# Conv mixer: input projection by token tiles with all channels, and the sample state prepared earlier

**Trace summary.** One profiled execution on the slowest core, in us unless ns is written; L12 is line 12 of the kernel. 1 busy time (PEld: TensorE's weight loads), 2 busy tenths in 40 slices (PEclk: granted clock), 3 DMA queues, 4 the chain that ended last, 5 costly groups with the idle time before them and its releaser, 6 DMA issues.

```text
span 4784.2 us, 83138 instructions; the slowest of 8 cores (4766.7 to 4784.2 us)
## 1 busy us (share of the span) xinstructions
PE 4566.8 (95%) x30378; PEld 2721.8 (57%) x30378; DVE 1715.3 (36%) x2958; ACT 1208.1 (25%) x2354; POOL 625.5 (13%) x1098
## 2 busy tenths in 40 slices
PE   7987999999999999998999968999999998999999
PEld 5554656555555455554656545665665654656564
DVE  2245333364232442325232334232633235232522
ACT  2123222232221331224221223121322224221421
POOL 2111111011010110102111101010110112010210
PEclk9999999999999999999999989999999999999999
DMA  8467727366363553533557365553562637536261
GB/s 161 88 101 135 129 49 143 58 101 109 56 108 61 104 94 60 94 62 65 99 123 125 57 124 93 96 103 70 102 114 55 122 56 118 92 60 111 48 104 49
DMA packets 297525, 442.65 MB, mean 93 GB/s; under 512 B 160735, under 2 KB 205983, under 8 KB 297118
## 3 DMA queue, kind: packets, MB, share of 16 engines
q0 software_dynamic: 87696, 319.79, 39.9%
q1 hardware_dynamic: 209438, 117.55, 11.6%
HBM read 705.68 MB, written 18.60 MB: 151 GB/s over the span
## 4 chain that ended last, share of the span: by engine, by line
PE 87%; DMA 3%; DVE 3%; issue 3%; ACT 2%; SPq 1%; POOL 0%; DVEq 0%; ACTq 0%; POOLq 0%
PE ps L1610 27%; PE ps L1593 26%; PE ps L1598 26%; PE ps L1693 4%; PE ps L1711 1%; PE ps L1701 1%; DMA big<-xg 1%; DMA big<-wst 1%; PE ps L1643 1%; PE ps L1648 1%; DMA xg<-big 1%; DVE big L1983 1%; PE ps L1660 1%; ACT big L1814 1%; DVE big L1970 1%
## 5 line engine op out<-in xcount | busy, mean ns | idle before, releaser
L1610 PE MATMUL ps<-big 128*128 128x512 bf16 (+1 forms) x6800 | 1465.2, 383 | 51.2 <-ACT big L1859 29.3
L1593 PE MATMUL ps<-big 128*128 128x384 bf16 (+4 forms) x8544 | 1441.2, 312 | 4.5 <-DMA big<-big 3.9
L1598 PE MATMUL ps<-big 128*128 128x384 bf16 (+4 forms) x8544 | 1439.5, 312 | 0.1
L1936 DVE TENSOR_TENSOR big<-ps,big 128x384 bf16<-128x384 f32 (+4 forms) x1068 | 555.4, 520 | 1863.6 <-PE ps L1598 1851.3
L1610 PEld LDWEIGHTS ps<-big 128*128 128x128 bf16 (+1 forms) x6800 | 647.3, 99 | 826.0 <-issue 90.5
L1593 PEld LDWEIGHTS ps<-big 128*128 128x128 bf16 x8544 | 832.7, 98 | 436.7 <-issue 9.2
L1598 PEld LDWEIGHTS ps<-big 128*128 128x128 bf16 x8544 | 833.5, 98 | 432.7 <-issue 3.0
L1797 ACT ACTIVATE big<-ps 128x384 f32<-128x384 f32 (+4 forms) x1068 | 491.3, 460 | 1917.3 <-PE ps L1593 1915.0
L2276 POOL DMA_DIRECT2D big<-wst x608 | 326.8, 544 | 2428.8 <-PE ps L1598 2006.4
L2280 POOL TENSOR_TENSOR big<-big 128x1 f32<-128x1 f32 x425 | 280.6, 661 | 1521.9 <-DVE big L1943 762.7
L1803 ACT ACTIVATE big<-ps 128x1024 bf16<-128x1024 f32 x192 | 196.1, 1022 | 607.2 <-PE ps L1610 604.4
(11 more groups left out here) (164 smaller groups left out, 1494.6 us busy)
## 6 DMA issues: line engine op xcount, KB each, us to landing
big<-wst POOLq DMA_DIRECT2D x608, 512.0 KB, 9.3
big<-gains SPq DMA_DIRECT2D x52, 512.0 KB, 6.3
big<-xg SPq DMA_DIRECT2D x48, 284.0 KB, 7.4
big<-xp SPq DMA_DIRECT2D x16, 512.0 KB, 5.6
yp<-big SPq DMA_DIRECT2D x16, 512.0 KB, 2.9
big<-xg SPq DMA_DIRECT2D x16, 283.0 KB, 9.4
xg<-big SPq DMA_DIRECT2D x32, 96.0 KB, 3.3
big<-xgs SPq DMA_DIRECT2D x12, 256.0 KB, 6.5
```

What stands on the lines that cost most here:

```text
L1593: m = e.matmul(psb(b)[:, 0:n], lhsT=gv[:, kc, jj * 128:(jj + 1) * 128], rhs=xn[:, kc, nt.sl], start=(kc == 0), stop=(kc == 7))
L1598: m = e.matmul(psb(b + 1)[:, 0:n], lhsT=uv[:, kc, jj * 128:(jj + 1) * 128], rhs=xn[:, kc, nt.sl], start=(kc == 0), stop=(kc == 7))
L1610: m = e.matmul(dst, lhsT=lhs[:, kc, t.sl], rhs=wv[:, k2, hf * 512:(hf + 1) * 512], start=(kc == 0), stop=(kc == nk - 1))
L1936: e.tensor_tensor(out=gb[:, j, nt.sl], in0=psb(b + 1)[:, 0:n], in1=sg[x_][:, 0:n], op=ALU.mult).then_inc(*up(('gb', u)))
```

**Timings so far.**

| | us |
|---|---|
| median of 3 runs | 4787.99 (4783.64 to 4788.47) |
| the profiled execution, its time | 4785.73 |
| its span, slowest core | 4784.2 |
| TensorE busy in it | 4566.8 (95%) |
| VectorE busy | 1715.3 (36%) |
| ScalarE busy | 1208.1 (25%) |
| GpSimd busy | 625.5 (13%) |

**Computes.**

```python
def conformer_conv(x, buf, w_in, conv_w, conv_b, ln_g, ln_b, w_out):
    a = x @ w_in                                          # (B, L, 2D)
    glu = a[..., :D_MODEL] * jax.nn.sigmoid(a[..., D_MODEL:])
    ext = jnp.concatenate([buf.astype(glu.dtype), glu], axis=1)   # (B, 30+L, D)
    c = depthwise_conv(ext, conv_w) + conv_b
    c = jax.nn.silu(layernorm(c, ln_g, ln_b))
    return c @ w_out, ext[:, -(CONV_A_WIDTH - 1):]
```

**Change tried.** The units now go by token tile: for each tile all eight channel blocks, with a `gstore` after the fourth and the eighth. The eight weight slots of the projection are all loaded before the borrowed ones, and none is free before the last tile; the four convolution tables are built in a row after the first tile. The windows are loaded in the order tile by tile, both halves, and the convolutions run the same way: tile 0 and half of tile 1 between the units, tiles 2 and 3 whole, behind the first rows of the output projection. The float buffers go from six slots to four, reused by every second convolution tile. The samples' state (load, doubling, store to DRAM) and the zeros ahead of the first window move from the mixer to a generator that runs during the first FFN, in two halves through a temporary tile.

```diff
@@ load_order @@
-                    for hf in range(2):
-                        for q in (2 * hf, 2 * hf + 1):
-                            cast(('ai', q, 0), ('in', 'a_w_in', q * 256))
-                            cast(('ai', q, 1), ('in', 'a_w_in', D + q * 256))
-                        if hf == 0:
-                            lend(('W', 0))
-                            lend(('W', 1))
-                            for i in range(2):
-                                lend(('CS', i))
-                            for i in range(4):
-                                lend(('F', i))
-                    lend(('W', 2))
-                    lend(('W', 3))
-                    lend(('H', 0))
-                    lend(('H', 1))
-                    for kb in range(4):
-                        cast(('ao', kb), ('row', 'a_w_out', kb))
+                    for q in range(4):
+                        cast(('ai', q, 0), ('in', 'a_w_in', q * 256))
+                        cast(('ai', q, 1), ('in', 'a_w_in', D + q * 256))
+                    for i in range(4):
+                        lend(('W', i))
+                    lend(('CS', 0))
+                    lend(('CS', 1))
+                    lend(('F', 0))
+                    lend(('F', 1))
+                    cast(('ao', 0), ('row', 'a_w_out', 0))
+                    cast(('ao', 1), ('row', 'a_w_out', 1))
+                    lend(('F', 2))
+                    lend(('F', 3))
+                    cast(('ao', 2), ('row', 'a_w_out', 2))
+                    cast(('ao', 3), ('row', 'a_w_out', 3))
@@ mixer_a @@
-        if smp:
-            put('sast', ('sast', 0), region[0])
-            put('zero30', ('zero30', 0))
-            put('xg0', ('xg0', 0), ('zero30', 0))
-        for i in range(NXB - 1 if smp else NXB):
+        for i in range(NXB):
             put('xrzero', ('xrzero', g, i), i, region[0])
             xrfree[i] = (('xrzero', g, i),)
-        items = [(ct, hf) for hf in range(2) for ct in range(NCT)]
+        items = [(ct, hf) for ct in range(NCT) for hf in range(2)]
...
         def fhalf(ct, hf):
             if ct == 's':
-                return fh[1] + (hf * 4 * NS,)
-            if hf == 0:
-                return fh[ct] + (0,)
-            if ct == 3:
-                return fh[0] + (0,)
-            return fx[ct % 2] + (0,)
+                return fh[0] + (hf * 4 * NS,)
+            return fh[2 * (ct % 2) + hf] + (0,)
...
         def conv(ct, cl):
             for c in cl:
-                if c == 4 and ct in (2, 3):
-                    ln_need(0)
-                elif c == 0 and ct == 's':
-                    ln_need(1)
+                if ct in (2, 3):
+                    ln_need(ct - 2)
+                elif ct == 's':
+                    ln_need(2)
                 conv_c(ct, c)
 
-        C1 = (4, 6)
-        mix = {(0, 2): [None, (0, [0]), None, (0, [2])],
-               (1, 0): [(1, [0]), (1, [2]), (2, [0]), (2, [2])],
-               (1, 1): [(3, [0]), (3, [2]), (0, [4]), (0, [6])]}
+        mix = {(1, 3): (0, [0]), (1, 4): (0, [2]), (1, 7): (0, [4]), (2, 0): (0, [6]), (2, 5): (1, [0]), (2, 6): (1, [2])}
         MODE.chain = 'all'
-        for hf, qs in enumerate(((0, 1), (2, 3))):
-            for nt in nts:
-                mx = list(mix.get((hf, nt.idx), ()))
-                for q in qs:
-                    for jj in range(2):
-                        unit(q, jj, nt)
-                        m_ = mx.pop(0) if mx else None
-                        if m_:
-                            conv(*m_)
-                    if nt.idx == 2:
-                        w_free([(g, 'ai', q, 0), (g, 'ai', q, 1)], done['u'])
-                ev = ('gst%d' % gk[0], g, hf, nt.idx)
-                put('gstore', ev, done['glu'], g, hf, nt, gk[0])
...
+        for nt in nts:
+            for q in range(4):
+                for jj in range(2):
+                    c = 2 * q + jj
+                    unit(q, jj, nt)
+                    if c % 4 == 3:
+                        hf = c // 4
+                        ev = ('gst%d' % gk[0], g, hf, nt.idx)
+                        put('gstore', ev, done['glu'], g, hf, nt, gk[0])
+                        gsfree[gk[0]] = (ev,)
+                        stored[nt.idx, hf] = ev
+                        if nt.idx == 2:
+                            haloed[hf] = ev
+                        gk[0] ^= 1
+                        xr_pump()
+                    if jj == 1 and nt.idx == 2:
+                        if q == 1:
+                            row_gains(3, 4)
+                        if q == 2:
+                            open_second()
                         w_free([(g, 'ai', q, 0), (g, 'ai', q, 1)], done['u'])
+                    if (nt.idx, c) in mix:
+                        conv(*mix[nt.idx, c])
+            if nt.idx == 0:
+                open_first()
...
-        conv(1, C1)
+        ALL = range(0, 8, 2)
+        conv(1, (4, 6))
         outp(taus[0:2], False)
-        conv(2, C1)
-        conv(3, [4])
+        conv(2, ALL)
         outp(taus[2:3], False)
-        conv(3, [6])
+        conv(3, ALL)
         outp(taus[3:4], False)
         if smp:
-            conv('s', range(0, 8, 2))
+            conv('s', ALL)
@@ setup_gen, which runs in the first FFN @@
+        put('zero30', ('zero30', 0))
+        put('xg0', ('xg0', 0), ('zero30', 0))
+        for hf in range(2):
+            while not pools['tmp']:
+                yield None
+            k, f = take('tmp')
+            put('sast', ('sast%d' % hf, 0), hf, k, f)
+            yield 8.0
+            put('sast2', ('sast2', hf), ('sast%d' % hf, 0), k)
+            put('xgs0', ('xgsin%d' % hf, 0), ('sast2', hf), hf, k)
+            give('tmp', k, ('xgsin%d' % hf, 0))
+            yield 3.0
```

More of the change, by code:

```diff
@@ L657, in xr_load @@
                     return False
-                src = (stored['xgs0'], stored['xgs1'])
+                src = (('xgsin0', 0), ('xgsin1', 0), stored['xgs1'])
             else:
                 ns = range(max(0, ct * CT - 30) // 384, (ct * CT + CT - 1) // 384 + 1)
-                if any((n, hf) not in stored for n in ns) or (b == NXB - 1 and smp and 'sast' not in stored):
+                if any((n, hf) not in stored for n in ns):
                     return False
@@ L694, in mixer_a @@
         gk = [0]
-        wslot, fh, fx, cs = [], [], [], []
+        wslot, fh, cs = [], [], []
         csfree = [(), ()]
@@ L702, in open_w, with open_first @@
             put('wtab', ('wtab', g, i), i, s, f)
-        def open_early():
-            open_w(0)
-            open_w(1)
+        def open_first():
+            for i in range(4):
+                open_w(i)
             for i in range(2):
@@ L710, in open_early, with open_second @@
                 csfree[i] = f
-            for i in range(4):
+            for i in range(2):
                 fh.append(lent((g, 'F', i)))
[L714 to L718, removed]
+        def open_second():
+            for i in range(2, 4):
+                fh.append(lent((g, 'F', i)))
         held_f = {}
@@ L873, in outp @@
             region[0] = (ev,)
-        conv(1, C1)
+        ALL = range(0, 8, 2)
+        conv(1, (4, 6))
         outp(taus[0:2], False)
-        conv(2, C1)
-        conv(3, [4])
+        conv(2, ALL)
         outp(taus[2:3], False)
-        conv(3, [6])
+        conv(3, ALL)
         outp(taus[3:4], False)
         if smp:
-            conv('s', range(0, 8, 2))
-        for i in (2, 3) + ((0, 1) if smp else ()):
+            conv('s', ALL)
+        for i in range(4):
             w_free([(g, 'W', i)], wconv[i])
@@ L893, in mixer_a @@
         for i in range(2):
-            w_free([(g, 'H', i)], done['silu'], done['conv'])
             w_free([(g, 'CS', i)], *csfree[i])
@@ L1533, in build_program @@
         xrs = [A.at(o + i * XRB, [2, 4, 512], BF16) for i in range(NXB)]
-        sast = A.at(o + 3 * XRB, [8, 480], BF16)
         o += NXB * XRB
@@ L1554, in build_program, with sast @@
         assert o <= G0 + GSZ, (o - G0, GSZ)
+        def sast(x_):
+            return tmp[x_][:, 0:960].bitcast(BF16).rearrange("p (c t) -> p c t", c=4)
         def slot(s, shape, dt=BF16):
@@ L2004, in vector_program @@
                 elif k == 'sast2':
-                    _, ev, ld = st
+                    _, ev, ld, x_ = st
                     e.wait_ge(*at(ld))
-                    e.tensor_scalar(out=sast, in0=sast, scalar1=2.0, scalar2=None, op0=ALU.mult).then_inc(*up(ev))
+                    e.tensor_scalar(out=sast(x_), in0=sast(x_), scalar1=2.0, scalar2=None, op0=ALU.mult).then_inc(*up(ev))
                 elif k == 'aglu':
@@ L2286, in gpsimd_program @@
                 elif k == 'sast':
-                    _, ev, f = st
+                    _, ev, hf, x_, f = st
                     for x in f:
                         e.wait_ge(*at(x))
-                    e.dma_start(out=sast, in_=saT[:, :, :]).then_inc(*up(ev, 16))
```

(5 more changed lines are left out.)

**Estimate beforehand.** TensorE was taken to set the end nearly everywhere, standing still for DMA of convolution windows where the change acts. 35 us of waits and about 5 for the clock, less some 12 given back, made 28 us less: 4760 us, range 4736 to 4790.

**After the run.** The edit saved 1.2% of the run time.

| | before | after |
|---|---|---|
| median, us | 4788.23 (4783.64 to 4800.75, 4 runs) | 4732.75 (4730.44 to 4734.62, 4 runs) |
| ratio | | 0.9878, 95% interval 0.9856 to 0.9900 |
| span of the profiled execution, slowest core | 4784.2 | 4731.6 |
| mean of the eight cores' spans | 4775.8 | 4722.8 |

The kernel became 1.2% faster, 55.5 us. In the new kernel the lines have other numbers: the units are L1631 and L1636, the convolution L1648, the output projection L1598, the swish L1847, the window loads L2401, the GLU stores L2392.

The account below looks back on a forecast made before the run.

Parts of the forecast that it names:

- 35 us of waits regained: Both groups' mixers: of 46 us of TensorE waits for convolution windows, 35 us come back, mostly from the 10.9 and 22.2 us waits.
- 5 us for the clock: Convolution matmuls after a wait: 64 take 3.38 us instead of 1.93 us at a lower clock; about 5 us regained.
- 12 us given back: Mixers: some 12 us lost to an in-order store and load chain, four VectorE table builds and a longer swish wait.
- a longer wait for the swish behind the LayerNorm: Tail, 24.6 us in the second group: more convolutions fill it but feed the same VectorE; part of some 12 us lost.
- 24 us for store and load against 21 to 24 us of units: First store to first convolution: eight units, 21 to 24 us, just about cover the 23.9 us from store start to convolution.
- The sample state, told as out of the way: First group's mixer: the sample state, which loaded the same DMA queues as the window stores, no longer does; no separate size.
- The rival, an in-order queue that falls behind the units, 4800 us: Convolutions between units each wait about 5 us, swish chain grows 10 us per group: 4800 us; chance of slower 0.12.

**Why the prediction was right and wrong.**

**Outcome and main cause.** The forecast was faster, 4760 us with 4736 to 4790 as the range; measured were 4732.75 us, 3 us below the range. The main cause was named rightly: TensorE no longer stands still for the convolution windows, which go out to DRAM and come back. On the profiled cores these waits fell from 45.8 us (18.4 + 27.4) to 2.3 us. For the second group, a kernel in the old order that read windows stored long before shows that they were the cause: with its loads spread out, the second mixer took 169.2 us instead of 186.2 us, and the gap before the output projection fell from 34.5 to 11.8 us, where the change brings it to 10.6 us. For the first group it is read from the traces alone.

**Which step failed.** The prediction added up 35 us of waits regained and 5 us for the clock, less 12 us given back, 28 us in all. The mechanism held, but two terms were mis-sized, both to the same side: the 12 us given back were about 2 us, and the 35 us were 43.5 us on the profiled cores.

**The term given back, 12 us, was the larger error: about 2 us.** It stood for a store and load chain in order on one queue, four table builds in a row, and a longer wait for the swish behind the LayerNorm, as four more convolutions per group stand in the tail. The queue and the table builds cost next to nothing where the units stand: TensorE was idle there for 0.3 us in the first group and 0.6 us in the second. The tails did grow, by 8.7 and 9.0 us, but the moved convolutions, 7.7 us per group, had left the stretch of the units, so the net is 1.0 and 1.3 us. Nor did the moved work shorten the waits of the tail: the second group's swish wait fell from 24.6 to 6.0 us, but other waits took its place (8.4 us for the squares, 1.7 us for the bias add on the profiled core), and TensorE's idle time in the two tails is 45.2 us after the change, 46.7 us before (means of the eight cores).

**The term that came back, 35 of 46 us, was too small: it was 43.5 us.** In the mean of the eight cores the waits put down to windows fell from 40.4 to 1.8 us, and all idle time ahead of the first output rows from 50.0 to 5.9 us. The prediction held 24 us for store and load against 21 to 24 us of units and called that just enough. But that trip had been measured while other transfers stood in the way. In the new kernel the first windows of the first group had landed 17.4 us after their store began (24.9 us before the change), and the convolution came 3.5 us later. The 22 us wait in the second group was for the most part not the trip: six weight loads, set free by the last units, ran beside those windows. With the weights held back, the same eight window loads went out in 8.58 us instead of 24.96 us and the wait shrank from 22.2 to 5.6 us. The Trainium skill, "DMA: Bandwidth & Descriptors", section "Queues, rings and completion order", says that each DMA engine takes turns between the queue rows it has work for. The 24.96 against 8.58 us agree with it. The prediction looked at no weight loads, so their share was not seen. The change does not remove this collision: 12 window DMAs still hold the SyncE queue for 31.7 us in the second group, but 17.5 us of that lie beside units.

**What the moved convolutions are worth.** Moving them is not shown to be a gain by itself. Seven eighths of this work, some 13.5 us, cut out of the new kernel left 4730.9 us, which is not told apart from 4732.75 us, and mixers shorter by 2.3 us in all: most of what was cut became idle time. The same cut in the old kernel gave no gain (ratio 0.9993, 0.9969 to 1.0016), because the waits for windows grew, from 25.3 to 32.5 us in the second group. The old order without waits for windows needs 169.2 us for the second mixer and the new one 156.8; the difference lies in the stretch of the units, where TensorE was idle for 8.9 us in the one and for 0.6 us in the other, and why it was idle there stays open.

**The clock, about 5 us, fits.** The first 64 convolution matmuls behind the 10.9 us gap took 3.38 us, and after the change, without a gap, 1.93 us. TensorE's busy time in both mixers fell from 277.9 to 272.5 us (means of the eight cores) with the same number of matmuls in the traces, and the granted clock of the second mixer rose from 0.86 to 0.91. No run parts the clock from the waits.

**The sample state, told as out of the way, is the smaller part.** Prepared early in the old kernel, and nothing else changed, it shortened the first mixer by 6.4 us of 21.5, with some 3 us of uncertainty, and gave a ratio of 0.999 (0.9979 to 1.0).

**The rival, an in-order queue that falls behind the units, 4800 us, did not come true in the change**, but its mechanism exists: four windows asked for at once in the old order held the SyncE queue for 29.34 us, GLU stores waited behind them, and the units stopped for 12.6 us. Its terms do not give its time: 5 us for each of the 12 convolutions between units in place of 46 us of waits, and 10 us more per group, would be 34 us slower than before, 4822 us.

**The sum.** In the means of the eight cores, idle time ahead of the first output rows fell by 44 us, idle time in the tails by 1.5 us, and busy time by 5.4 us. These 51 us in the mixers stand beside 53 us in the mean span and 55.5 us in the medians; the few us beyond the mixers were not traced further.

**What to carry to other kernels.**

A long wait for one transfer has to be read with all that was on the DMA engines at that time: here weights set free by the last units nearly tripled the time in which the needed loads were handed over. Holding the weights back only passed the wait on; what helped was to give the waiting engine independent work between store and use. Work that is moved into a stretch with waits is priced at both ends: here 7.7 us per group left the stretch of the units and the tail grew by 8.7 to 9.0 us, though TensorE had been idle in it for 20 us and more. A wait that gets shorter under its name need not have gone; the idle time of the whole stretch tells.

**What was not expected of the hardware.**

Handing a DMA over is not free of the engines' load: eight window DMAs of 284 KB took the SyncE queue 8.58 us without weight loads beside them and 24.96 us with six of 512 KB, and 16 of them, also beside weight loads, 29.34 us. In that time nothing behind them on the queue starts, be it a store or a gain vector: in the second mixer after the change the gains were late and VectorE waited 6.9 us for them. TensorE showed idle time of up to 2.9 us in the middle of a group of matmuls, with no releaser in the trace (7.1 us in four stops in the second mixer after, 1.6 us before). The two long stops, 2.69 and 2.89 us, fell where the DMA engines were busy for 0.9 or more of the time, one of 1.20 us where they were busy for 0.1; the cause was not tried.
